# Expert query tiles and first expert layer: one 512-column matmul for the high weights, sums joined on VectorE

### What is the reference?

```python
def peer(h, w_q, key1, key2, u_tab, v_tab):
    t = h.reshape(T, D)                                   # T = 256, D = 2048
    q = (t @ w_q).reshape(T, 8, 256)                      # the query tiles
    s1 = einsum('thd,hkd->thk', q[..., :128], key1)
    s2 = einsum('thd,hkd->thk', q[..., 128:], key2)
    # top 16 of each, top 16 of their sums, softmax: 128 experts and weights per token
    act = gelu(einsum('td,thkd->thk', t, u_tab[idx]))     # the first expert layer
    return einsum('thk,thkd->td', wgt * act, v_tab[idx])
```

### Which lines change?

The high and low parts of the tokens are put beside each other (slots `T + 2*m` and `T + 2*m + 1`), so that one matmul of 512 columns multiplies the high weights by both and fills a whole bank; the low weights times high tokens go into the first 256 columns as before. ScalarE copies the second half of the bank to SBUF (`carry`), VectorE adds the first half to it (`join`) and releases the bank. In the expert layer the Gelu is an operation of its own (`activate`), issued by ScalarE a tile later, and the spill waits for it. In `output_stage` the prescaled tokens move to other slots (`PLAIN`). In the last part of `expert_input` SyncE issues the load of `v[r]` ahead of a spill. The diff, cut to its core:

```diff
 # output_stage, TensorE
+                    if j >= 32:
+                        pe.matmul(k.ps[j % 4][:], wh, flat(k.r(T + 2 * kt, 2)), start=(kt == 0), stop=False,
+                                  skip_group_check=True)
+                        mm = pe.matmul(out, wl, hi(kt), start=False, stop=(kt == KT - 1), skip_group_check=True)
+                        continue
 # output_stage, ScalarE
-            def evacuate(m):
+            def carry(m):
                 act.wait_ge(k.half_done, 2 * (s + 32 + m + 1))
-                act.activation(tile(Q, m), k.ps[m % 4][:, 0:L], ACT.Copy).then_inc(k.tile_out, 1)
+                act.copy(tile(Q, m), k.ps[m % 4][:, L:2 * L]).then_inc(carried, 1)
 # output_stage, VectorE
+            def join(m):
+                dve.wait_ge(carried, m + 1)
+                dve.tensor_tensor(tile(Q, m), k.ps[m % 4][:, 0:L], tile(Q, m), ALU.add).then_inc(k.tile_out, 1)
...
+                if i >= 67 and i % 2:
+                    join((i - 67) // 2)
+            join(15)
 # expert_input, SyncE
             def spill(t0, g, r, buffer):
-                sp.wait_ge(k.tile_out, g * SLOTS + (e0 + t0 + r + 1))
+                sp.wait_ge(activated, g * SLOTS + (t0 + r + 1))
...
             for r in range(2):
-                spill(124, 0, r + 1, late)
                 sp.wait_ge(k.lo_done, 2 * (s + tiles - 2 + r) + 2)
                 sp.dma_start(k.raw(r), v[r]).then_inc(k.raw_loaded[r], 16)
+                spill(124, 0, r + 1, late)
 # expert_input, TensorE
-                    pe.matmul(out, wh, hi(kt), start=(kt == 0), stop=False)
-                    pe.matmul(out, wh, lo(kt), start=False, stop=False)
-                    mm = pe.matmul(out, wl, hi(kt), start=False, stop=(kt == KT - 1))
+                    pe.matmul(k.ps[r][:], wh, flat(k.r(pair_slot + 2 * kt, 2)), start=(kt == 0), stop=False,
+                              skip_group_check=True)
+                    mm = pe.matmul(k.ps[r][:, 0:L], wl, k.r(pair_slot + 2 * kt, 1)[:, 0, :], start=False,
+                                   stop=(kt == KT - 1), skip_group_check=True)
 # expert_input, ScalarE
-                act.activation(buffer(r), k.ps[r % 4][:, 0:L], ACT.Gelu_apprx_tanh).then_inc(k.tile_out, 1)
+                act.copy(buffer(r), k.ps[r % 4][:, L:2 * L]).then_inc(carried, 1)
+
+            def activate(t0, g, r, buffer):
+                act.wait_ge(k.tile_out, g * SLOTS + (e0 + t0 + r + 1))
+                act.activation(buffer(r), buffer(r), ACT.Gelu_apprx_tanh).then_inc(activated, 1)
...
                 for r in range(SLOTS):
-                    for q in range(2):
-                        high(4, g, r, q)
-                    evacuate(0, g, r + 3, early)
+                    high(4, g, r, 0)
+                    activate(0, g, r + 2, early)
+                    high(4, g, r, 1)
+                    carry(0, g, r + 3, early)
...
+            activate(LAST, 0, 2, late)
             act.wait_ge(k.weighted, 1)
...
-            evacuate(LAST, 0, 3, late)
+            carry(LAST, 0, 3, late)
+            activate(LAST, 0, 3, late)
 # expert_input, VectorE
+            def join(t0, g, r, buffer):
+                dve.wait_ge(carried, g * SLOTS + (t0 + r + 1))
+                dve.tensor_tensor(buffer(r), k.ps[r % 4][:, 0:L], buffer(r), ALU.add).then_inc(k.tile_out, 1)
...
             for i in range(2 * CHOOSE):
                 low(0, 0, i // 2, i % 2)
+                if i % 2 and i > 1:
+                    join(0, 0, i // 2 - 1, early)
...
+            join(LAST, 0, 3, late)
```

More of the change, by code:

```diff
@@ L57, in __init__ @@
         self.arena = sb("arena", [P, 200, L])
-        self.rounded = [nc.alloc_sbuf_tensor_at(f"rounded{q}", [P, 4, L], F32R, offset=at + q * 4 * L * 4)
-                        for q in range(50)]
+        self.rounded = [nc.alloc_sbuf_tensor_at(f"rounded{q}", [P, 8, L], F32R, offset=at + q * 8 * L * 4)
+                        for q in range(25)]
         self.dt_raw = sb("dt_raw", [P, L])
@@ L110, in r, with halves @@
     def r(self, slot, n):
-        return self.rounded[slot // 4][:, slot % 4:slot % 4 + n, :]
+        return self.rounded[slot // 8][:, slot % 8:slot % 8 + n, :]
+    def halves(self, slot, part, n):
+        return self.r(slot, 2 * n).rearrange("p (s m) c -> p s m c", m=2)[:, :, part, :]
     def raw(self, r):
@@ L2270, in output_stage @@
     tile = lambda slot, j: k.t(slot + j, 1)[:, 0, :]
-    M_HI, M_LO, X1, T_HI, T_LO, SQ, Q, KEYS = 96, 64, 80, 32, 48, 112, 64, 104
+    M_HI, M_LO, X1, T, PLAIN, SQ, Q, KEYS = 96, 64, 80, 32, 116, 112, 64, 104
     inverse = k.gst[:, 0, :]
@@ L2280, in output_stage @@
                              "inverted", "row_ready", "scaled", "t_high", "t_low"))
+        carried = sem("carried")
         block = stage.enter_context(nc.Block())
@@ L2326, in _ @@
                     (lambda kt: k.r(M_HI + kt, 1)[:, 0, :]), (lambda kt: k.r(M_LO + kt, 1)[:, 0, :])) if j < 32 else (
-                    (lambda kt: k.r(T_HI + kt, 1)[:, 0, :]), (lambda kt: k.r(T_LO + kt, 1)[:, 0, :]))
+                    (lambda kt: k.r(T + 2 * kt, 1)[:, 0, :]), None)
                 out = k.ps[j % 4][:, 0:L]
@@ L2363, in prescale @@
             def prescale(m):
-                act.activation(tile(T_LO, m), tile(X1, m), ACT.Identity, scale=k.gain2[:, m:m + 1]).then_inc(spread, 1)
-            def evacuate(m):
+                act.activation(tile(PLAIN, m), tile(X1, m), ACT.Identity, scale=k.gain2[:, m:m + 1]).then_inc(spread, 1)
+            def carry(m):
                 act.wait_ge(k.half_done, 2 * (s + 32 + m + 1))
-                act.activation(tile(Q, m), k.ps[m % 4][:, 0:L], ACT.Copy).then_inc(k.tile_out, 1)
+                act.copy(tile(Q, m), k.ps[m % 4][:, L:2 * L]).then_inc(carried, 1)
             act.activation(root15, k.ps[4][:, 0:L], ACT.Sqrt, bias=k.eps[:, 0:1], scale=1.0 / P).then_inc(rooted15, 1)
@@ L2390, in _ @@
                         act.wait_ge(scaled, m // 4 + 1)
-                        act.activation(k.r(T_HI + m, 1)[:, 0, :], tile(T_LO, m), ACT.Identity,
+                        act.activation(k.r(T + 2 * m, 1)[:, 0, :], tile(PLAIN, m), ACT.Identity,
                                        bias=k.mod_x[:, 48 + m:49 + m]).then_inc(t_high, 1)
                 if i >= 67 and i % 2:
-                    evacuate((i - 67) // 2)
-            evacuate(15)
+                    carry((i - 67) // 2)
+            carry(15)
         @block.vector
@@ L2444, in _ @@
                     for c in range(4):
-                        dve.tensor_tensor(k.t(T_LO + 4 * c, 4), k.t(T_LO + 4 * c, 4), row, ALU.mult).then_inc(scaled, 1)
+                        dve.tensor_tensor(k.t(PLAIN + 4 * c, 4), k.t(PLAIN + 4 * c, 4), row, ALU.mult).then_inc(scaled, 1)
                         for m in range(4 * c, 4 * c + 4):
                             dve.wait_ge(t_high, m + 1)
-                            dve.scalar_tensor_tensor(out=k.r(T_LO + m, 1)[:, 0, :], in0=tile(T_LO, m), scalar=k.mod_x[:, 48 + m:49 + m],
-                                                     in1=k.r(T_HI + m, 1)[:, 0, :], op0=ALU.add, op1=ALU.subtract).then_inc(t_low, 1)
+                            dve.scalar_tensor_tensor(out=k.r(T + 2 * m + 1, 1)[:, 0, :], in0=tile(PLAIN, m),
+                                                     scalar=k.mod_x[:, 48 + m:49 + m], in1=k.r(T + 2 * m, 1)[:, 0, :],
+                                                     op0=ALU.add, op1=ALU.subtract).then_inc(t_low, 1)
+                if i >= 67 and i % 2:
+                    join((i - 67) // 2)
+            join(15)
     k.raws += tiles
@@ L2456, with expert_input @@
 TOPK = 16
-def expert_input(k, u, hi, lo, q_slot, key_slot, score_slot, w_slot, acts_dram, v):
+def expert_input(k, u, pair_slot, q_slot, key_slot, score_slot, w_slot, acts_dram, v):
     nc = k.nc
@@ L2488, in expert_input @@
             "weights_placed", "one_hots_read", "weights_kept"))
+        carried, activated = sem("carried"), sem("activated")
         block = stage.enter_context(nc.Block())
@@ L2546, in half @@
                 pe.wait_ge(k.lo_done, g * (2 * SLOTS) + (2 * (s + t0 + r) + q + 1))
-                out = k.ps[r][:, 0:L]
                 for m in range(8):
@@ L2604, in high, with carry @@
                 act.activation(k.staged(0, q), k.raw(r % 2)[:, q * 1024:(q + 1) * 1024], ACT.Copy).then_inc(k.hi_done, 1)
-            def evacuate(t0, g, r, buffer, first=False):
+            def carry(t0, g, r, buffer, first=False):
                 act.wait_ge(k.half_done, g * (2 * SLOTS) + 2 * (s + t0 + r + 1))
@@ L2624, in placing @@
                 for r in range(SLOTS):
-                    for q in range(2):
-                        high(60, g, r, q)
+                    high(60, g, r, 0)
+                    if r >= 2:
+                        activate(60, g, r - 2, late)
+                    else:
+                        activate(56, g, r + 2, early if first else late)
+                    high(60, g, r, 1)
                     if r > 0:
```

(49 more changed lines are left out.)

### What does the profiler show before the change?

One profiled execution on the slowest core, in us unless ns is written; L12 is line 12 of the kernel. 1 busy time (PEld: TensorE's weight loads), 2 busy tenths in 40 slices (PEclk: granted clock), 3 DMA queues, 4 the chain that ended last, 5 costly groups with the idle time before them and its releaser, 6 DMA issues. The chain is left out here.

```text
span 4398.5 us, 74466 instructions
## 1 busy us (share of the span) xinstructions
PE 4266.1 (97%) x28495; PEld 3742.9 (85%) x28495; DVE 2844.0 (65%) x4813; ACT 1824.8 (41%) x2684; POOL 215.6 (5%) x532
## 2 busy tenths in 40 slices
PE   8999999999998999999999999999999999999999
PEld 1984444968998889899999999788888899999999
DVE  5549875777687765447766665555555567765746
ACT  1520000454663334444445554444444464454534
POOL 0000000000004630000000000000000100200000
PEclk9999999999999999999999999999999899999999
DMA  9457653437876335456655555666666454444454
GB/s 366 159 201 270 235 229 134 149 134 273 283 240 188 102 112 179 163 190 204 204 193 179 176 180 175 228 215 215 215 216 217 144 184 173 148 155 153 173 191 154
DMA packets 211401, 846.41 MB, mean 192 GB/s; under 512 B 67536, under 2 KB 105696, under 8 KB 122096
## 3 DMA queue, kind: packets, MB, share of 16 engines
q1 hardware_dynamic: 211184, 843.37, 55.0%
HBM read 792.85 MB, written 50.45 MB: 192 GB/s over the span
## 5 line engine op out<-in xcount | busy, mean ns | idle before, releaser
L2551 PE MATMUL bank<-rounded,rounded 128*128 128x256 f32 x2048 | 593.2, 290 | 6.9 <-DVE rounded L2681 6.9
L2553 PE MATMUL bank<-rounded,rounded 128*128 128x256 f32 x2048 | 581.9, 284 | 0.0
L2552 PE MATMUL bank<-rounded,rounded 128*128 128x256 f32 x2048 | 581.9, 284 | 0.0
L3343 PE MATMUL bank<-rounded,rounded 128*128 128x256 f32 x1856 | 535.0, 288 | 7.2 <-DVE rounded L3589 3.9
L3344 PE MATMUL bank<-rounded,rounded 128*128 128x256 f32 x1856 | 527.2, 284 | 0.0
L3345 PE MATMUL bank<-rounded,rounded 128*128 128x256 f32 x1856 | 527.2, 284 | 0.0
L286 DVE TENSOR_TENSOR rounded<-arena,rounded 128x1024 fp32r<-128x1024 f32 x255 | 312.4, 1226 | 303.1 <-ACT rounded L279 303.1
L2604 ACT ACTIVATE rounded<-arena 128x1024 fp32r<-128x1024 f32 x256 | 271.0, 1059 | 429.2 <-PE bank L2553 428.3
L3589 DVE TENSOR_TENSOR rounded<-arena,rounded 128x1024 fp32r<-128x1024 f32 x230 | 289.8, 1260 | 239.5 <-ACT rounded L3390 238.9
L201 PE MATMUL bank<-arena 128*128 128x512 f32 x1024 | 441.7, 593 | 2.3 <-PEq L101 2.3
L279 ACT ACTIVATE rounded<-arena 128x1024 fp32r<-128x1024 f32 x255 | 270.4, 1061 | 391.8 <-PE bank L2905 384.6
(11 more groups left out here) (494 smaller groups left out, 9756.3 us busy)
## 6 DMA issues: line engine op xcount, KB each, us to landing
arena<-in_w_in SPq DMA_DIRECT2D x244, 1024.0 KB, 4.8
arena<-in_peer_u SPq DMA_DIRECT2D x128, 1024.0 KB, 5.0
arena<-in_peer_v SPq DMA_DIRECT2D x128, 1024.0 KB, 4.8
arena<-in_w_mod SPq DMA_DIRECT2D x96, 1024.0 KB, 6.7
arena<-in_w_out SPq DMA_DIRECT2D x40, 1024.0 KB, 4.8
arena<-in_w_conv_out SPq DMA_DIRECT2D x16, 1024.0 KB, 4.8
arena<-in_w_dn_out SPq DMA_DIRECT2D x16, 1024.0 KB, 4.7
arena<-in_peer_w_q SPq DMA_DIRECT2D x16, 1024.0 KB, 5.5
```

Source lines behind the costliest of these rows:

```text
L2551: pe.matmul(out, wh, hi(kt), start=(kt == 0), stop=False)
L2552: pe.matmul(out, wh, lo(kt), start=False, stop=False)
L2553: mm = pe.matmul(out, wl, hi(kt), start=False, stop=(kt == KT - 1))
L3343: pe.matmul(out, wh, hi(kt), start=(kt == 0), stop=False)
```

### How fast was the old version?

| | before |
|---|---|
| median of 3 runs | 4401.9 us (4399.85 to 4403.81) |
| span of the profiled execution | 4398.5 us |
| TensorE matmul busy | 4266.1 us, 97% of the span |
| VectorE busy | 2844.0 us, 65% |
| ScalarE busy | 1824.8 us, 41% |
| mean granted TensorE clock | 0.986 of full speed |
| expert tiles on TensorE | first start 1932.6 us, last 2741.3 us |

### What was expected?

The prediction took TensorE's back-to-back matmul stream to bound the kernel in both places. From 4401.9 us it took off 28 us and added 4.8 us of costs, giving 4379 us, with a range of 4369 to 4390 us.

### Faster or slower?

About level: a run takes 0.42% less time than it did.

The changed kernel takes 4382.79 us (median of 5 runs, 4381.86 to 4386.92), against 4401.9 us (4399.85 to 4404.6) before. The ratio is 0.9958, with a 95% interval of 0.9946 to 0.9969: 19.1 us or 0.42% faster.

The account below looks back on a forecast made before the run.

Parts of the forecast that it names:

- TensorE bounds both places: Query tiles and expert stage: TensorE streams matmuls back to back and bounds the kernel; the rest fits beside it.
- The price of a block: 16 + 128 tiles, 16 blocks each: two 0.12 us steps become one of 0.228 us, saving 0.012 us, about 28 us.
- The add on VectorE: Beside the selection: one 0.42 us add a tile delays a low part 0.2 to 0.4 us, mostly fits; 1.5 us allowed.
- The reload at the end: Expert stage's end: tile 124 is spilled half a tile later, so the reload TensorE awaits comes about 1.8 us later.
- About 1 us more at the stage's end and 0.5 us after the query tiles: Last carry, add and Gelu in series add about 1 us before the stage barrier; carry and add 0.5 us after query tiles.
- The rival: Selection bursts plus the add make each of 112 halves 0.3 us late: 34 us, near 4413 us; slower by over 0.2%: 0.04.

### Why was the prediction right, and where its sum was off?

The main cause: the high weights are now multiplied once, with 512 columns, and not twice with 256, so one matmul in three is gone in 2304 blocks, and with it its fixed part and its weight load. A half (8 blocks, half a weight tile) went from 2.88 to 2.77 us, 13 ns a block, where it runs undisturbed. With the wide matmul alone (no copy, no add, Gelu as before) the kernel took 4375.2 us against 4400.68 us, and the expert stage was 23.4 us shorter; in the changed kernel it was 18.1 us shorter, and the whole took 4382.79 us against 4401.9 us.

- *TensorE bounds both places.* Right: it stayed 97% busy, and the stage shortened by what it saved.
- *The price of a block: two starts of 0.120 us become one of 0.228 us, 28 us in all.* Right in kind, near in size. The part in the expert stage would be 25 us; 23.4 us were measured with the matmul alone. The terms differ, though: 13 ns a block beside the selection, and 10 ns beside the one-hot matmuls, with and without the rest of the change. Reading the busy column would have gone wrong: there two matmuls of 284 ns become one of 403 ns, which promises 165 ns a block.
- *The add on VectorE mostly fits into its idle time; 1.5 us allowed.* This is the term that was mis-sized: beside the selection the changed kernel gave back 4.2 us against the wide matmul alone. The idle times of 0.20 and 0.86 us before VectorE's low parts were read rightly, but where 1.6 us of selection fell on the half with the add, a low part came 0.1 us late. The room from the end of a low part to TensorE's first matmul of that half was taken too large: not 0.5 us but 0.36 us before, and 0.26 us once TensorE is faster. Nor was the lateness the price. After it TensorE's halves were 2.83 instead of 2.77 us for 190 us, at a granted clock of 1.00. With the same work dealt out as 1.15 and 1.65 us in place of 1.40 and 1.40, no such stretch arose and 109 halves beside the selection took 302.5 instead of 306.6 us, joins and all. With extra VectorE work and no joins at all, one of two late low parts brought the 2.83 us halves about.
- *Waits at the selection's end: no term of their own.* There the changed kernel lost 1.2 us more against the wide matmul alone. About 0.2 us of it is a longer stop (3.15 against 2.92 us); the rest is the half behind it, 5.25 us at a granted clock of 0.50 against 4.20 us at 0.65. With the selection dealt out otherwise, that half took 4.30 us at 0.64 behind a stop of 3.24 us, so the added work is not shown to be the cause.
- *The reload at the end comes 1.8 us later.* Wrong: TensorE's wait for it grew from 4.19 to 4.40 us only. The reload was issued 1.3 us later behind the last load of weights, but it landed 0.7 to 0.8 us behind that load of 1 MB in either kernel. The forecast followed the issue and not the queue.
- *About 1 us more at the stage's end and 0.5 us after the query tiles.* Right: 0.93 us (1.84 to 2.77) and 0.48 us (1.25 to 1.73).
- *The rival, VectorE late in each of 112 halves.* It took place in small: one late low part was enough for the longer steps, but these cost 0.055 us a half and not 0.3.

So the costs were forecast at 4.8 us and come to 6.7 us by these rows: 5.3 us in the expert stage (the change against the wide matmul alone, the reload included), 0.93 and 0.48 us at the two stage ends. The forecast had 3.3 us for the first of them, with one term 2.7 us too small, another 1.6 us too large and none for the 1.2 us at the selection's end; that the sum came near is in part luck.

The two profiled executions differ by 17.7 us: 3.9 us up to the first expert matmul, 18.1 us in the expert stage, then 0.9, 2.8 and 0.6 us given back in the wait behind it, in the next stage and in the rest. Of the 3.9 us, 1.8 us lie ahead of the first query tile, which the change does not touch. The next stage, which it does not touch either, took 703.0 us before and 705.8 us after, and between 703 and 709 us in other kernels with the same code in it. Some 1.7 us of this are clock: the mean granted clock of the changed kernel is 0.91 between 2740 and 2760 us, behind a stop of 2.0 us, and in the kernel before it is 1.00 throughout this stage. What is left stays unassigned.

The chain alone, with the narrow matmuls kept, took 4402.39 us against 4400.68 us, a difference within its interval. Added work that is nearly free beside the slower stream was not free beside the faster one.

The Trainium skill, in "TensorE: Matmul & The Clock Gate", section "Back-to-back issue gap", puts the distance of two isolated matmuls at columns / 2.4 + 2.5 ns. By it, as an estimate, the change would save 2.5 ns a block and 6 us in all. The trace has 120 and 228 ns where that formula gives 109 and 216, and the measurement decides: 13 ns a block are saved here.

### What carries over to other kernels?

Price a matmul by the distance between starts at two widths, never by its busy time: merging two matmuls of 256 columns with the same weights saved 10 to 13 ns here. At 128 columns the distance was that of the weight loads. Before an engine beside the stream gets more work, look for its fullest piece and not its mean idle time, reckon its room at the faster pace of the stream, and deal divisible work out around the new operation. A reload that was issued 1.3 us later cost 0.2 us here, as it landed behind a larger transfer ahead of it in the same queue in either kernel.

### What did the runs show of the hardware that was not expected?

- TensorE's block has two lengths at the same granted clock of 1.00. One matmul of 512 and one of 256 columns take 0.3467 us in the kernel with the wide matmul alone and 0.3533 us on average in the changed one, both between 2100 and 2200 us: 0.236 in place of 0.232 us from the wide matmul to the narrow one, 0.117 in place of 0.115 us from the narrow one on. The longer blocks came behind late operands (after stops of about 0.1 and 1.2 us, and not after one of 0.6 us followed by one of 0.1 us) and lasted from four halves up to 190 us. A stop of some microseconds ended them in the changed kernel; in the kernel with extra VectorE work halves of 2.83 us stood behind such a stop as before it, and with the wide matmul alone they began there. They came with and without traffic of other engines on the banks, in most of the query tiles too. With three matmuls of 256 columns no half of the selection was lengthened. The cause is open.
- At 128 columns a stream of matmuls is paced by its weight loads: splitting one of 256 columns into two of 128 added 0.101 us each time, 207 us in all, with no column more.
- How long the lower clock lasts behind a stop differs between kernels of nearly the same code: behind the stop at the selection's end, of 2.9 to 3.2 us, the next half ran at a mean granted clock of 0.65, 0.64 and 0.50 in three of the kernels, and took 4.20, 4.30 and 5.25 us.
